# Modulation parts summed four at a time, h made in two halves, rows left unpermuted in a two-layer decoder trunk

## The chip, the cores and the metric

One Trainium2 chip, one of its cores. The metric is device microseconds of one execution of the whole kernel. The kernel is written with hand-placed semaphores: every engine (TensorE "PE", VectorE "DVE", ScalarE "ACT", GpSimd "POOL", and the queue engine SyncE "SP") runs its own list in the order of the code, and waits where the code says so.

## The reference, cut to what matters

```python
for l in range(2):
    mod = silu(c) @ w_ada[l] + b_ada[l]                 # 1024 x 6144; six parts of 1024
    sh_m, sc_m, g_m, sh_f, sc_f, g_f = split(mod, 6)
    h = rmsnorm(x, norm_mix_g[l]) * (1 + sc_m) + sh_m
    if l == 0:                                          # z = h @ w_in, 5 x 512 columns
        u, v, b_gate, c_gate, x_in = split(h @ w_in)
        y = concat(u * (W_s @ norm(v) + b), b_gate * conv3(c_gate * x_in)) @ w_out
    else:                                               # trailing means, 4 channel groups
        y = pool(h) @ w_pool * pool_scale
    x = x + g_m * y
    h = rmsnorm(x, norm_ffn_g[l]) * (1 + sc_f) + sh_f
    x = x + g_f * hier_moe(h)                           # 32 experts, top 2 in one of 4 groups
out = rmsnorm(x, final_norm_g)
```

All is float32, 1024 tokens of 1024 channels. Products are made as three rounded ones (high x high, high x low, low x high), so every large operand exists as a "high" tile (an ACT copy to fp32r) and a "low" tile (the difference, made by DVE or POOL).

## The kernel before, in words

**Front.** The two parts of `mod` that the first h needs are summed first on DVE into `cond_acc0`, and turned into columns by PE (`mod_ready0`). Then h, kept as columns [128 channels, 8 groups k, 1024 tokens], is made group by group: ACT makes `h_hi` (L805), DVE the float32 h in place (L1049) and the low part of the even groups (L1053), POOL the low part of the odd groups (L641), after the low part of the first weight piece (L635).

**Projection.** 16 weight pieces of 128 columns are multiplied with h, each for two halves of the tokens: 32 units of 24 matmuls (`project`, L1508 to L1510), in the order piece 0 half 0, piece 0 half 1, piece 1 half 0, and so on. Units 24 to 31 can only leave their banks when DVE has started on the convolution, and DVE starts on it after the stores of all modulation rows.

**The other ten parts of mod** run beside it. SP loads them in 80 transfers of [128 rows, 1024 columns], 512 KB each, into four buffers; DVE multiplies each by a column of silu(c) and adds it to an accumulator (L1074). After eight of them PE sums the accumulator over the partitions with a matrix of ones (`sum_part`, L1488, put behind the projection unit that `PART_BEHIND` names), and ACT or DVE copies one row out, times a gain where there is one (L1062), for a store to DRAM. Later loads broadcast these rows to all partitions.

**v and out stage.** Eight tiles of v (L1548 to L1550), each followed one tile later by the spatial product (L1561); then the out projection, tile by tile (L1579 to L1581). Its first tile waits for the low parts of `out_w`, five by DVE (L1158) and three by POOL (L667). Per tile follow the residual (L1136, L1137), and two steps behind it on DVE the modulated rows `xn` (L1145, L1147), which PE transposes (L1456) and multiplies with the router weights (L1536).

**Experts** (`moe`, once per layer): 32 blocks of 128 gathered rows. Per block PE does 72 matmuls of 512 columns, 8 transposes of gathered rows (L1456) and 4 of the activation (L1623); DVE makes six low parts (L1307) and `act_rows` (L1317). The weights are loaded with channel d = 8p + k on partition p, so the transposes must deliver the channels in that order. Before, DVE writes `xn` and `act_rows` permuted (the address step between two results is 128 elements), so that each transpose reads 128 neighbours.

**Middle stage** (layer 1's mixer): per tile combine two expert rows (L1408, L1409), modulate (L1422, L1425), pool on PE (L1720, L1723), multiply (L1736), times `grow[0]` and add (L1432, L1433), then the entry rows as above.

## Time and profile before

| what | value |
|---|---|
| median of 3 runs | 1832.71 us (1831.83 to 1834.99) |
| the profiled execution | 1832.13 us, span 1830.3 us |
| busy in the span | PE 90%, DVE 85%, ACT 56%, POOL 25% |
| mean granted TensorE clock | 0.943 |

The span is the time between the first and the last instruction of the profile; 1.8 us lie around it. A busy share is an average over stages with different limits, so the stages are read one at a time.

### The profile page before, as it was taken

The numbers are of one execution on the slowest core, as the hardware profiler recorded it, in microseconds if no ns is written. First come the engines' busy times: TensorE is split into PE (matmuls) and PEld (weight loads), VectorE is DVE, ScalarE is ACT, GpSimd is POOL, SyncE is SP. The second block draws the span as 40 slices with busy tenths as digits, with TensorE's granted clock in tenths as the row PEclk, the third lists the DMA queues.
The fourth block names the chain that finished last, engine by engine and source line by source line (L and its number), as shares of the span: only waits on it lengthen the run. The fifth ranks groups of instructions, "written<-read, shape, count | busy, mean of one in ns | idle before, by whom it ended". The sixth has DMA issues, their size and how long they took to land. (4 is left out here: it accounts for less than half of the span.)

```text
span 1830.3 us, 20029 instructions
## 1 busy us (share of the span) xinstructions
PE 1642.7 (90%) x7847; PEld 1364.1 (75%) x7847; DVE 1554.5 (85%) x1099; ACT 1030.9 (56%) x840; POOL 449.5 (25%) x230
## 2 busy tenths in 40 slices
PE   3799999897699999999999858689999999999980
PEld 3577787686588888888888747678888888888870
DVE  4878685554699999999999859669999999999976
ACT  6221112222477777777777524457777777777742
POOL 1412130430422422323323100012422323222210
PEclk8899999997699999999999979779999999999995
DMA  9699712213699999999999935159999999999947
GB/s 336 202 314 316 270 69 85 85 41 134 239 359 371 384 387 388 386 388 386 383 387 392 387 145 207 58 186 355 385 378 389 390 385 383 385 383 388 390 190 282
DMA packets 125270, 547.62 MB, mean 299 GB/s; under 512 B 24003, under 2 KB 42975, under 8 KB 76021
## 3 DMA queue, kind: packets, MB, share of 16 engines
q1 hardware_dynamic: 91934, 497.98, 72.0%
q0 software_dynamic: 18432, 33.60, 4.9%
q10 hardware_dynamic: 14808, 14.73, 2.4%
q8 instruction: 64, 1.05, 0.2%
q14 instruction: 32, 0.26, 0.0%
HBM read 533.61 MB, written 46.17 MB: 317 GB/s over the span
## 5 line engine op out<-in xcount | busy, mean ns | idle before, releaser
L1307 DVE TENSOR_TENSOR unit_low<-unit,unit_high 128x2048 fp32r<-128x2048 f32 x384 | 856.1, 2283 | 14.2 <-ACT unit_high L919 13.9
L919 ACT ACTIVATE unit_high<-unit 128x2048 fp32r<-128x2048 f32 x384 | 735.5, 1915 | 38.6 <-DMA unit<-in_moe_w_up_dram 12.2
L1604 PE MATMUL ps<-unit_high,block_columns_high 128*128 128x512 f32 x1024 | 406.6, 397 | 8.4 <-DVE block_columns_low L1312 8.4
L714 POOL DMA_INDIRECT expert_rows<-y_out,assignment x64 | 206.0, 3219 | 807.6 <-DVE y_out L1339 794.6
L1606 PE MATMUL ps<-unit_high,block_columns_low 128*128 128x512 f32 x1024 | 400.9, 392 | 0.0
L1605 PE MATMUL ps<-unit_low,block_columns_high 128*128 128x512 f32 x1024 | 400.5, 391 | 0.0
L1604 PEld LDWEIGHTS ps<-unit_high,block_columns_high 128*128 128x128 f32 x1024 | 193.5, 189 | 48.5 <-DVE block_columns_low L1312 10.1
L1606 PEld LDWEIGHTS ps<-unit_high,block_columns_low 128*128 128x128 f32 x1024 | 193.2, 189 | 41.3
L1605 PEld LDWEIGHTS ps<-unit_low,block_columns_high 128*128 128x128 f32 x1024 | 193.5, 189 | 38.6
L1616 PE MATMUL ps<-unit_high,act_columns_high 128*128 128x512 f32 x512 | 206.6, 404 | 9.9 <-DVE unit_low L1307 9.8
L1618 PE MATMUL ps<-unit_high,act_columns_low 128*128 128x512 f32 x512 | 201.4, 393 | 0.0
L1617 PE MATMUL ps<-unit_low,act_columns_high 128*128 128x512 f32 x512 | 200.7, 392 | 0.0
L708 POOL DMA_INDIRECT gathered<-normed_rows,token x64 | 112.4, 1757 | 148.1 <-issue 77.4
L938 ACT ACTIVATE act_columns_high<-ps 128x512 fp32r<-128x512 f32 x64 | 38.3, 599 | 190.0 <-PE ps L1623 190.0
L1074 DVE SCALAR_TENSOR_TENSOR cond_acc<-cond_w,c_act,cond_acc 128x1024 f32<-128x1024 f32 x70 | 111.9, 1598 | 23.5 <-DMA cond_w<-in_w_ada_dram 15.8
L1508 PE MATMUL ps<-h_columns_high,in_w_high 128*128 128x512 f32 x256 | 107.3, 419 | 14.8 <-POOL h_columns_low L641 8.7
L1616 PEld LDWEIGHTS ps<-unit_high,act_columns_high 128*128 128x128 f32 x512 | 97.1, 190 | 28.9 <-issue 10.8
L1618 PEld LDWEIGHTS ps<-unit_high,act_columns_low 128*128 128x128 f32 x512 | 96.9, 189 | 21.0
L1617 PEld LDWEIGHTS ps<-unit_low,act_columns_high 128*128 128x128 f32 x512 | 97.3, 190 | 18.5
L1312 DVE TENSOR_TENSOR block_columns_low<-ps,block_columns_high 128x1024 fp32r<-128x1024 f32 x64 | 78.3, 1224 | 28.7 <-ACT block_columns_high L873 28.5
L1509 PE MATMUL ps<-h_columns_low,in_w_high 128*128 128x512 f32 x256 | 102.1, 399 | 0.0
L1510 PE MATMUL ps<-h_columns_high,in_w_low 128*128 128x512 f32 x256 | 101.9, 398 | 0.0
(216 smaller groups left out, 2022.8 us busy)
## 6 DMA issues: line engine op xcount, KB each, us to landing
unit<-in_moe_w_gate_dram SPq DMA_DIRECT2D x128, 1024.0 KB, 7.6
unit<-in_moe_w_up_dram SPq DMA_DIRECT2D x128, 1024.0 KB, 7.3
unit<-in_moe_w_down_dram SPq DMA_DIRECT2D x128, 1024.0 KB, 8.1
cond_w<-in_w_ada_dram SPq DMA_DIRECT2D x80, 512.0 KB, 5.2
y_in<-expert_rows SPq DMA_DIRECT2D x16, 1024.0 KB, 7.1
x_rows<-in_x_dram SPq DMA_DIRECT2D x8, 1024.0 KB, 9.8
cond_w<-in_w_ada_dram SPq DMA_DIRECT2D x8, 1024.0 KB, 11.1
in_w<-in_w_in_even_dram ACTq DMA_DIRECT2D x12, 512.0 KB, 7.9
```

Of the source, the lines that this page charges most:

```text
L708: g.indirect_dma_start(out=dst[:, :], out_offset=None, in_=xn_dram[l], in_offset=bass.IndirectOffsetOnAxis(ap=index, axis=0), bounds_check ...
L714: g.indirect_dma_start(out=y_dram[l], out_offset=bass.IndirectOffsetOnAxis(ap=index, axis=0), in_=src[:, :], in_offset=None, bounds_check= ...
L919: a.activation(high[k][:, :], raw[i % SLOTS][:, :], ACT.Copy).then_inc(unit_high, 1)
L1074: ch.link(v.scalar_tensor_tensor(out=acc[n % 2][:, :], in0=cond[k % CONDS][:, :], scalar=c_act[:, k:k + 1], in1=acc[n % 2][:, :] if k else ...
L1307: v.tensor_tensor(low[i % SLOTS][:, :], raw[i % SLOTS][:, :], high[k][:, :].bitcast(F32), ALU.subtract)\
L1508: mm(BANK[u % 4], w_hi, h_hi[:, k, tokens], start=k == 0, stop=False)
L1604: mm(dst, xT_hi[:, q, :], high[k][:, cols], start=q == 0, stop=False)
L1605: mm(dst, xT_hi[:, q, :], low[i % SLOTS][:, cols], start=False, stop=False)
L1606: last = mm(dst, xT_lo[:, q, :], high[k][:, cols], start=False, stop=q == KD - 1)
L1616: mm(BANK[2 + half], aT_hi[:, q, :], high[k][:, cols], start=q == 0, stop=False)
L1617: mm(BANK[2 + half], aT_hi[:, q, :], low[i % SLOTS][:, cols], start=False, stop=False)
L1618: last = mm(BANK[2 + half], aT_lo[:, q, :], high[k][:, cols], start=False, stop=q == KF - 1)
```

## The change

1. **Quads.** The ten parts are taken as two groups of four and one of two. A transfer still has 128 partitions of 4 KB, but now partition j*32 + r holds row r of part j (64 rows of two parts in the last group). The accumulator is summed by PE with a matrix `pick` that adds each quarter by itself, so one sum gives four rows. There are three sums (behind units 13, 21, 24), three row operations on DVE and three stores, these by SP; the bias rows are loaded straight into the accumulators, and there are five buffers. silu(c) is made in more layouts by six small loads on ACT's queue at the start. The gain rows of layer 0 (`grow`) are no longer copied out of PSUM but loaded from DRAM.
2. **h in halves.** h is made for tokens 0 to 511 and then for 512 to 1023, by ACT and DVE alone; DVE also makes the low parts of pieces 0 and 1. The first four units are ordered piece 0 and piece 1 for half 0, then both for half 1.
3. **Out stage.** All eight low parts of `out_w` go to DVE; tile 0 has buffers of its own and its high part is made before the last tile of v; its matmuls are ordered so that each low part is used by both halves at once; the last spatial product goes behind tile 0. The entry steps of layer 0 run one tile earlier.
4. **Rows unpermuted.** `xn` and `act_rows` are written as neighbours, and PE's transposes read them with a step of 8 (`strided_to_columns`) or 4 elements.
5. **Middle.** `grow[0]` is multiplied into `pool_w` once (`pool_columns`, on DVE in the third expert block), so the residual is one addition; the loads of expert rows wait for `c_ss` instead of `x_mixed1`.

```diff
+        QUADS = [(0, 2, 4), (1, 0, 4), (1, 4, 2)]
+        QUAD_BEHIND = {13: 0, 21: 1, 24: 2}
+        CONDS = 5
+        ORDER = [(0, 0), (1, 0), (0, 1), (1, 1)] + [(w, half) for w in range(2, PIECES) for half in range(2)]
...
+            def quad_loads(n, i):
+                l, m0, parts = QUADS[n]
+                rows = P // parts
+                for j in range(parts):
+                    sp.dma_start(acc[n][j * rows:j * rows + 1, :], b_ada[l:l + 1, (m0 + j) * D:(m0 + j + 1) * D])\
+                      .then_inc(bias_loaded, 16)
+                for g in range(D // rows):
+                    if i >= CONDS:
+                        sp.wait_ge(cond_used, i - CONDS + 1)
+                    sp.dma_start(cond[i % CONDS][:, :],
+                                 w_ada[l, g * rows:(g + 1) * rows, m0 * D:(m0 + parts) * D]
+                                 .rearrange("r (j d) -> j r d", d=D)).then_inc(cond_loaded[i % CONDS], 16)
...
-            piece_low(0)
-            for k in range(1, KD, 2):
-                pool.wait_ge(h_dve, h_made(k))
-                g.tensor_tensor(h_lo[:, k, :], hT[:, k, :], h_hi[:, k, :].bitcast(F32), ALU.subtract).then_inc(h_pool, 1)
-            for w in range(1, PIECES):
+            for w in range(2, PIECES):
                 piece_low(w)
...
+            def quad_rows(n):
+                parts, one = QUADS[n][2], PLUS_ONE[n]
+                dve.wait_ge(part_summed, n + 1)
+                dve.wait_ge(gain_loaded, 16 * len(GAINS))
+                v.scalar_tensor_tensor(out=mod_rows[n][0:parts, :], in0=ROWS[n % 2][0:parts, :],
+                                       scalar=ident[0:parts, one:one + 1], in1=mod_rows[n][0:parts, :],
+                                       op0=ALU.add, op1=ALU.mult).then_inc(row_out, 1)
...
-                v.tensor_tensor(xn[t % 2][:, :].rearrange("p (k q) -> p q k", q=P),
-                                tmp_row[l][:, :].rearrange("p (q k) -> p q k", k=KD),
-                                b_ffn[l][:, :].rearrange("p (q k) -> p q k", k=KD), ALU.add).then_inc(xn_ready, 1)
+                v.tensor_tensor(xn[t % 2][:, :], tmp_row[l][:, :], b_ffn[l][:, :], ALU.add).then_inc(xn_ready, 1)
...
-                return v.tensor_tensor(act_r[:, :].rearrange("p (k q) -> p q k", q=P),
-                                       BANK[1].rearrange("p (q k) -> p q k", k=KF),
-                                       sig[:, :].rearrange("p (q k) -> p q k", k=KF), ALU.mult)
+                return v.tensor_tensor(act_r[:, :], BANK[1], sig[:, :], ALU.mult)
...
+            def strided_to_columns(dst, src):
+                by_k = src[:, :].rearrange("p (q k) -> p k q", k=KD)
+                for k in range(KD):
+                    last = nc.tensor.transpose(dst[:, k * P:(k + 1) * P], by_k[:, k, :], ident[:, :])
+                return last
...
-                    tmp = y_in[t % YB][:, 0, :]
-                    ch.link(v.tensor_tensor(tmp, PA[1], grow[0][:, :], ALU.mult))
-                    v.tensor_tensor(xr[:, t, :], xr[:, t, :], tmp, ALU.add).then_inc(x_mixed1, 1)
+                    v.tensor_tensor(xr[:, t, :], xr[:, t, :], PA[1], ALU.add).then_inc(x_mixed1, 1)
```

DVE's list where h is made, before (L1049 makes h, L1053 its low part):

```order
L1049 TENSOR_SCALAR h_columns<-h_columns,a_mix,mod_columns 128x1024
L1053 TENSOR_TENSOR h_columns_low<-h_columns,h_columns_high 128x1024
L1049 TENSOR_SCALAR h_columns<-h_columns,a_mix,mod_columns 128x1024 x2
L1053 TENSOR_TENSOR h_columns_low<-h_columns,h_columns_high 128x1024
L1049 TENSOR_SCALAR h_columns<-h_columns,a_mix,mod_columns 128x1024 x2
```

The same place after the change (L1068 makes h, L1060 its low part, L1047 the low part of a weight piece):

```order
L1068 TENSOR_SCALAR h_columns<-h_columns,a_mix,mod_columns 128x512
L1060 TENSOR_TENSOR h_columns_low<-h_columns,h_columns_high 128x512
L1068 TENSOR_SCALAR h_columns<-h_columns,a_mix,mod_columns 128x512
L1060 TENSOR_TENSOR h_columns_low<-h_columns,h_columns_high 128x512 x2
L1047 TENSOR_TENSOR in_w_low_99<-in_w_95,in_w_high_103 128x1024
```

The operations are half as long, all low parts are on DVE, and every other group's h has gone to ACT.

DVE's list between the last tile of v and the first residual, before (the low parts of `out_w` are L1158, the residual L1136 and L1137, the entry rows L1145 and L1147):

```order
L1158 TENSOR_TENSOR out_w_low_113<-out_w_109,out_w_high 128x1024 x2
L1158 TENSOR_TENSOR out_w_low_114<-out_w_110,out_w_high 128x1024 x2
L1158 TENSOR_TENSOR out_w_low_115<-out_w_111,out_w_high 128x1024
L1125 TENSOR_TENSOR gate_tmp<-ps,spatial_bias 128x512
L1127 TENSOR_TENSOR mix_a<-mix_a,gate_tmp 128x4x128
L1136 TENSOR_TENSOR residual_tmp<-ps,gain_row_168 128x1024
L1137 TENSOR_TENSOR x_rows<-x_rows,residual_tmp 128x1024
L1136 TENSOR_TENSOR residual_tmp<-ps,gain_row_168 128x1024
L1137 TENSOR_TENSOR x_rows<-x_rows,residual_tmp 128x1024
L1142 RECIPROCAL rstd<-root_mean_square 128x1
```

And after:

```order
L1178 TENSOR_TENSOR out_w_low_114<-out_w_110,out_w_high 128x1024 x4
L1178 TENSOR_TENSOR out_w_low_115<-out_w_111,out_w_high 128x1024 x2
L1178 TENSOR_TENSOR out_w_low_116<-out_w_112,out_w_high 128x1024
L1178 TENSOR_TENSOR out_w_low_117<-out_w_113,out_w_high 128x1024
L1147 TENSOR_TENSOR gate_tmp<-ps,spatial_bias 128x512
L1149 TENSOR_TENSOR mix_a<-mix_a,gate_tmp 128x4x128
L1158 TENSOR_TENSOR residual_tmp<-ps,gain_row_171 128x1024
L1159 TENSOR_TENSOR x_rows<-x_rows,residual_tmp 128x1024
L1164 RECIPROCAL rstd<-root_mean_square 128x1
```

Eight low parts stand where five stood, and the entry rows follow after one residual instead of two.

## Rows read from the trace of the kernel before

**Rows 1.** The page: busy time by engine

```profile
PE 1642.7 (90%) x7847; PEld 1364.1 (75%) x7847; DVE 1554.5 (85%) x1099; ACT 1030.9 (56%) x840; POOL 449.5 (25%) x230
```

**Rows 2.** Windows: stretch, its length, busy us of each engine, clock, DMA share, GB/s

```profile
704.50:722.20 17.70, 17.70 (x86) 14.75 (x85) 16.66 (x11) 13.29 (x10) 4.18 (x3) 1.00 1.00 391
48.20:67.90 19.70, 10.88 (x25) 6.51 (x26) 19.30 (x13) 5.61 (x6) 13.38 (x5) 0.67 0.40 135
62.90:218.90 156.00, 149.71 (x610) 116.19 (x609) 128.14 (x85) 29.20 (x39) 36.55 (x13) 0.98 0.86 294
313.70:341.80 28.10, 17.86 (x82) 12.44 (x82) 19.95 (x14) 10.55 (x14) 17.75 (x7) 0.88 0.49 187
341.80:429.70 87.90, 87.90 (x442) 74.32 (x441) 43.57 (x33) 19.71 (x35) 27.51 (x14) 1.00 0.09 37
429.70:453.00 23.30, 16.41 (x88) 16.02 (x86) 9.47 (x10) 7.02 (x10) 0.00 (x0) 0.62 0.39 145
1071.50:1151.60 80.10, 62.74 (x428) 57.81 (x428) 74.55 (x71) 31.68 (x54) 1.84 (x2) 0.92 0.47 179
```

**Rows 3.** Timeline, 43 to 67 us: start, length, instruction, what ended the idle time

```profile
43.71 9.15 ACT L805 ACTIVATE h_columns_high<-h_columns,mod_columns,a_mix 128x1024 fp32r<-128x1024 f32 x8
...
48.20 0.77 PE L1508 MATMUL ps<-h_columns_high,in_w_high 128*128 128x512 f32 x1 [6.01 <-DVE h_columns_low L1053]
...
66.43 0.66 PE L1508 MATMUL ps<-h_columns_high,in_w_high 128*128 128x512 f32 x1 [3.14 <-POOL h_columns_low L641]
```

**Rows 4.** Groups of instructions, 62.9 to 218.9 us

```profile
L1074 DVE SCALAR_TENSOR_TENSOR cond_acc<-cond_w,c_act,cond_acc 128x1024 f32<-128x1024 f32 x70 | 111.9, 1598 | 23.5 <-DMA cond_w<-in_w_ada_dram 15.8 <-DVE cond_acc L1074 1.1
L1488 PE MATMUL ps<-cond_acc,ones 128*128 128x512 f32 x36 | 17.6, 613 | 3.1 <-DVEq L1079 3.1
```

**Rows 5.** Timeline of DVE, 216 to 262 us

```profile
217.19 1.28 DVE L1074 SCALAR_TENSOR_TENSOR cond_acc<-cond_w,c_act,cond_acc 128x1024 f32<-128x1024 f32 x1 [0.96 <-DMA cond_w<-in_w_ada_dram]
...
228.25 1.29 DVE L1105 TENSOR_TENSOR conv_in<-ps,conv_in 128x512 f32<-128x512 f32 x2 [8.21 <-DMA mod_rows<-mod_row]
...
261.02 1.29 DVE L1105 TENSOR_TENSOR conv_in<-ps,conv_in 128x512 f32<-128x512 f32 x2
```

**Rows 6.** Timeline of DVE, 314 to 342 us

```profile
314.40 0.69 DVE L1112 TENSOR_REDUCE v_sum_squares<-v_squares 128x8 f32<-128x512 f32 x1 [2.65 <-ACT v_squares L887]
...
318.71 14.43 DVE L1158 TENSOR_TENSOR out_w_low<-out_w,out_w_high 128x1024 fp32r<-128x1024 f32 x5
...
341.78 1.23 DVE L1136 TENSOR_TENSOR residual_tmp<-ps,gain_row 128x1024 f32<-128x1024 f32 x1 [6.94 <-PE ps L1581]
```

**Rows 7.** Timeline of DVE, 440 to 454 us

```profile
440.88 0.16 DVE L1142 RECIPROCAL rstd<-root_mean_square 128x1 f32<-128x1 f32 x1 [4.48 <-ACT root_mean_square L776]
...
453.04 0.46 DVE L1177 TENSOR_TENSOR logits<-ps,router_b 128x288 f32<-128x288 f32 x1 [8.30 <-PE ps L1536]
```

**Rows 8.** Groups of instructions, 1109.8 to 1142 us (three tiles of the middle stage)

```profile
L1720 PE MATMUL ps<-band,h_rows 128*128 128x128 f32 x49 | 11.1, 316 | 2.9 <-DVE h_rows L1425 2.9
L1736 PE MATMUL ps<-pool_w,pooled_columns 128*128 128x256 f32 x48 | 11.1, 384 | 1.1 <-DVE x_rows L1433 1.1
...
L1147 DVE TENSOR_TENSOR xn<-modulate_tmp,ffn_shift_row 128x1024 f32<-128x1024 f32 x4 | 7.8, 1951 | 0.1
...
L1433 DVE TENSOR_TENSOR x_rows<-x_rows,y_in 128x1024 f32<-128x1024 f32 x3 | 3.7, 1225 | 0.1
```

**Rows 9.** Groups of instructions, 600 to 1000 us (expert blocks); the last row: 100 to 330 us

```profile
L1317 DVE TENSOR_TENSOR act_rows<-ps,silu_rows 128x512 f32<-128x512 f32 x23 | 25.4, 1104 | 0.0
...
L1456 PEld LDWEIGHTS ps<-ident,gathered 128*128 128x128 f32 x176 | 20.6, 140 | 2.8
...
L1105 DVE TENSOR_TENSOR conv_in<-ps,conv_in 128x512 f32<-128x512 f32 x8 | 5.2, 688 | 10.5 <-DMA mod_rows<-mod_row 8.2 <-PE ps L1510 2.2
```

**Rows 10.** DMA packets in two stretches: 0.5 to 2.8 us, 600 to 1000 us

```profile
DMA packets 56, 0.01 MB, mean 6 GB/s; under 512 B 28, under 2 KB 56, under 8 KB 56
...
DMA packets 26167, 154.66 MB, mean 387 GB/s; under 512 B 5822, under 2 KB 5822, under 8 KB 8790
```

More of the change, by code:

```diff
@@ L626, in _ @@
             g.sem_inc(consts, 1)
+            for i, tile in enumerate((pick4, pick2)):
+                note(g.memset(tile[:, :], 0.0))
+            for tile in mod_rows:
+                note(g.memset(tile[:, :], 1.0))
+            settle()
+            for parts in (4, 2):
+                for j in range(parts):
+                    rows = P // parts
+                    note(g.memset(pick[parts][j * rows:(j + 1) * rows, j:j + 1], 1.0))
+                settle()
             pool.wait_ge(x_T, NT)
-            for q in range(2):
-                note(g.memset(bias[q][:, :], 0.0))
+            for tile in acc:
+                note(g.memset(tile[:, :], 0.0))
             settle()
@@ L831, in _ @@
-            load_gain(0)
+            for half in range(2):
+                tokens = slice(half * CH, (half + 1) * CH)
+                for b in range(KD // 2):
+                    for k in (2 * b, 2 * b + 1):
+                        a.activation(h_hi[:, k, tokens], hT[:, k, tokens], ACT.Identity, scale=a_m[:, k:k + 1],
+                                     bias=mod_c[:, SH_M, k:k + 1]).then_inc(h_act, 1)
+                    if half == 0 and b == 0:
+                        piece_high(1)
+                    act.wait_ge(h_act, 12 * half + 3 * b + 2)
+                    a.activation(hT[:, k, tokens], hT[:, k, tokens], ACT.Identity, scale=a_m[:, k:k + 1],
+                                 bias=mod_c[:, SH_M, k:k + 1]).then_inc(h_act, 1)
@@ L1088, in conv @@
+            i = 0
+            for n in range(len(QUADS)):
+                i = quad_sum(n, i)
+                if n:
+                    quad_rows(n - 1)
+            quad_rows(len(QUADS) - 1)
             def conv(m):
@@ L1155, in _ @@
                 if k == NT:
-                    for q in LOW_BY_DVE:
+                    for q in range(KD):
                         dve.wait_ge(w_high, out_high(q))
@@ L1368, in moe @@
                     activation_rows(n)
+                    if n == 2:
+                        pool_columns()
                     if n + 1 < n0 + NE:
@@ new lines, in project @@
+                if u >= 4:
+                    done = u - 3
+                    pe.wait_ge(*((proj_kept, done) if done <= 6 * KA else (z_kept, done - 6 * KA)))
+                tokens = slice(half * CH, (half + 1) * CH)
+                for k in range(KD):
+                    if u in (0, 2):
+                        pe.wait_ge(h_low, half * KD + k + 1)
+                    w_hi, w_lo = piece_hi[w % HRING][:, k, :], piece_lo[w % RING][:, k, :]
+                    mm(BANK[u % 4], w_hi, h_hi[:, k, tokens], start=k == 0, stop=False)
+                    mm(BANK[u % 4], w_hi, h_lo[:, k, tokens], start=False, stop=False)
+                    last = mm(BANK[u % 4], w_lo, h_hi[:, k, tokens], start=False, stop=k == KD - 1)
@@ L1538, in entry_logits, with spatial @@
                 last.then_inc(logit_done, 1)
+            def spatial(t):
+                pe.wait_ge(v_ready, t + 1)
+                if t == 0:
+                    pe.wait_ge(ws_masked, 1)
+                else:
+                    pe.wait_ge(ya_ready, t)
+                for h in range(HEADS):
+                    q = (h % 2) * HD
+                    last = mm(PM[q:q + HD, (h // 2) * P:(h // 2 + 1) * P], v_n[t % 2][:, h * HD:(h + 1) * HD],
+                              wsT[:, h, :], start=True, stop=True)
+                last.then_inc(sgu_done, 1)
             pe.wait_ge(w_low, PIECES + 1)
             pe.wait_ge(z_kept, 2 * KA)
-            for k in range(NT + 1):
+            for k in range(NT):
                 if k < NT:
```

383 lines of the change are left out of this document (171 added, 212 removed).

## The prediction

> **What bounds the kernel now.** The page comes first: PE is busy 90% of the span and DVE 85% [rows 1], so no single engine can be named for the whole, and I read windows by stage [rows 2]. The two expert stages are by far the longest. One block there takes 17.70 us with PE busy for all of them, DVE for 16.66, and the DMA engines share 1.00 at 391 GB/s. PE sets the end: 72 matmuls of 512 columns at 0.227 us are 16.3, and twelve transposes of about 0.11 are 1.4. DVE or POOL time saved in a block is worth nothing; PE time added in one counts 64 times. So a gain has to come from the stretches in which PE waits, and the other windows show five: the start of the projection (48.2 to 67.9: PE works 10.88 of 19.7), the end of the modulation, the start of the out stage (313.7 to 341.8: 17.86 of 28.1), the end of the mix loop (429.7 to 453: 16.41 of 23.3 at a granted clock of 0.62) and the middle stage (62.74 of 80.1). Between them PE is full (62.9 to 218.9: 149.7 of 156; 341.8 to 429.7: all 87.9).
>
> The timelines say who is waited for. In the first units it is DVE and then POOL, which makes a low part 3.14 us too late for a unit under way [rows 3]. In the modulation DVE's 70 multiply-adds take 111.9 us (mean 1598 ns, with 23.5 idle, 15.8 of it for transfers), and nine of the ten sums cost PE 17.6 [rows 4]. Then DVE stands 8.21 us for the stores of the rows before the convolution may begin at 228.25; its last operation on a projection unit is at 261.0 [rows 5], and v starts at about 262. In the out stage DVE makes low parts for 14.43 us from 318.7, three more come from POOL, and the first residual waits until 341.78 [rows 6].
>
> **The change, part by part.** All sums are made against the profiled execution: span 1830.3, and 1.8 around it, 1832.1, which is 0.6 under the median of the runs.
>
> *h in halves and ten sums to three.* Operations of half the tokens last some 0.6 to 0.7 us where 1.06 to 1.2 stand now, so unit 0 ends at about 55 and the fourth at about 73 instead of 84.5: 12 us earlier on PE. Seven sums fewer are 7 x 17.6/9 = 13.7 us [rows 4]. Neither counts by itself: PE would merely reach unit 24 earlier, and behind it the third sum waits for the last accumulator. What covers these 26 us is the modulation.
>
> *The pace of the modulation.* DVE has the same 80 multiply-adds and SP moves the same 42 MB. Now they take 62.9 to 218.5. The floor by DVE is 80 x 1.598 = 128 us; by transfers it is the share 0.86 of 156, 134 us. Five buffers instead of four, no store and no row operation between parts, fewer weight pieces in the same time: I take 143, between the floor of 134 and the present 156, from 61 to 204. PE waits there behind unit 24, so its sum starts at once and ends at 206; then 1.2 us for the row operation and about 4.2 for the store: the convolution starts at 211.5 instead of 228.25. But seven units now follow the third sum: 7 x 24 x 0.227 = 38.2, to 244.4, and 2.2 more until the last is copied out (an L1105 is 1.29). v starts at 246.6 instead of 262.0: **-15.4**. With the pace at either end this term runs from -24 to about -2.
>
> *Out stage.* Now 28.1 us lie between 313.7 and the first residual [rows 2, 6]. After: v's last normalization 3.8, the gate 1.4, eight low parts of 1.23, the matmuls of the last one 1.4, and 1.5 for a lower clock: 18. **-10.** That two halves share each low part removes half a tile of PE work from behind the last of them. Nothing covers the three low parts that go from POOL to DVE, they are in the sum: 8 x 1.23 = 9.8 against 14.43 us for five now, which ran beside POOL's (17.75 of the 28.1 us [rows 2]); if DVE keeps the old 2.9 us each, the term is gone (23 instead of 9.8, +3).
>
> *Mix loop and its end.* With the entry rows one tile earlier, one more entry's PE work (1.0 + 1.9) and the last spatial product (1.1) lie inside: up to +5. The tail goes from 23.3 to 15.8, since it now lacks one entry step and its two waits of 4.48 and 8.30 [rows 7] overlap with less: -7.5. **-2.5.**
>
> *Middle.* Three tiles take 32.2 us, 10.73 each, and PE idles 2.9 + 1.1 in them behind DVE [rows 8]. The change takes one 128x1024 operation of 1225 ns and some 0.7 of the permuted write of L1147 (1951 against 1225) from DVE. DVE then needs 8.8 a tile, and PE 10.73 - 4.0/3 = 9.4 becomes the limit. I take 1.0 a tile, eight tiles: **-8**, and -1 in the tail. If DVE's order keeps it on the path the gain is 0; by DVE alone it would be 15.
>
> *Experts.* `act_rows` becomes an unpermuted write: 1104 ns now, 688 for a plain 128x512 sum [rows 9]. 64 x 0.4 us on DVE, hidden by PE (17.70 to 16.66); at the two starts and ends, where PE waits, I take -2. `pool_columns` is one operation of 2048 elements, at most 2.3 us, over twice the slack of one block: +1.
>
> *The transposes with a step.* No row shows one. They are 12 x 64 in the blocks, where PE is full. In a transpose the rows are what is loaded as weights (the identity moves), so the stepped read falls in the weight load. Bounds: nothing, since a load takes 140 ns for 128 columns [rows 9], one column in 1.1 ns, while PE reads moving columns in 227/512 = 0.44 ns each; a read twice as slow would still keep up with the load. The other bound is what a step costs DVE: (1951-1225)/1024 = 0.71 ns an element [rows 8], (1104-688)/512 = 0.81 [rows 9]. At one element per column and partition that is 8 x 128 x 0.71 = 0.73 us a block, x 64 = 47, if only the eight row transposes pay, and 12 x 128 x 0.81 x 64 = 80 if all do. I take nothing: the row of PE is nearer than those of another engine. The Trainium skill, "SBUF — State Buffer", section "Door 1: The DMA port swizzle", says that SBUF is read in short lines and that an access pays for each new one, so that a float32 step of 4 is still free and one of 8 isn't; by it the eight pay and the four of `act_rows` don't, and the sum would be that of the first rival's lower end.
>
> Sum: -15.4 - 10 - 2.5 - 9 - 1 = -37.9, so **1794 us**.
>
> **The rivals.**
> (1) *The step costs PE.* A transpose of 140 ns would become 0.23 us, in each of 64 blocks, with no cover. For: both DVE operations with a step are 60% dearer than plain ones [rows 8, 9]. Against: PE's own pace leaves room. 1794 + 47 = 1841 to 1794 + 80 = 1874: slower than before. It decides from 38/768 = 50 ns a transpose on. Chance 0.19.
> (2) *The quad transfers use few DMA engines.* A transfer now takes four pieces of the source (two in the last group), 32 rows each. For: DMA work isn't always spread over 16. At the start of the kernel three loads of 8, 8 and 12 rows leave 28 rows and just 28 other packets, so a load of fewer than 16 rows seems to run on as many engines as it has rows [rows 10]. Against: the other side has 128 partitions. At 387/16 = 24.2 GB/s an engine [rows 10], four engines move 512 KB in 5.4 us and two in 10.8: 64 x 5.4 + 16 x 10.8 = 520 instead of 143, so the quads end near 580 and the kernel near 2160. The Trainium skill, "DMA: Bandwidth & Descriptors", section "Why a DMA increments its semaphore by 16 and not by 1", has the engine count as the largest divisor up to 16 of both sides' slowest dimensions, which would be this case. Chance 0.15.
> (3) *The pace of the modulation stays at 156 or near it*, because transfers of DVE's and ACT's data share the engines anyway: 1794 + 13, about 1808. Chance 0.10.
>
> **How the numbers follow.** The forecast has 0.52 and (3), which lies inside its range, 0.10; (1) 0.19, (2) 0.15, and 0.04 for anything else, which I split over same and slower. The likeliest one's own range is 1780 to 1809: the pace of the modulation is worth 9 down and 13 up, the middle 7 down and 9 up, not all at once. The range must hold 8 in 10, so it also takes in (1): 1774 to 1876; (2) is left out. A change under 0.2% (3.7 us) can't be told from none here. Faster 0.66, same 0.04, slower 0.30.
>
> **What the profile after would show.** The quad loads landing about 5 us after issue and DVE's multiply-adds at a pace of 1.8 us (three times that: rival 2). PE idle behind unit 24, the convolution from 211, v from 247. The first residual about 18 us after v's last tile. The end of the mix loop near 16 us, the middle stage near 72. An expert block of 17.70 with transposes of 140 ns: if it is 18.4 or more, rival 1 holds. The prediction is wrong if a block is longer, or if the accumulators are ready after 217.

## The result: 2158.2 us, 18% slower

| | median | runs | ratio to before, 95% interval |
|---|---|---|---|
| before | 1832.27 us | 4 (1831.16 to 1834.99) | |
| after | 2158.2 us | 4 (2157.82 to 2158.73) | 1.178 [1.176, 1.180] |

The forecast was 1794, its range 1774 to 1876. The result is the number that rival 2 gives (near 2160). The page of the kernel after (span 2157.0): busy time of PE, the granted TensorE clock and the DMA share in 40 slices, GB/s in the same slices, and the multiply-adds of the modulation.

```profile
PE 1629.6 (76%) x7819; PEld 1365.1 (63%) x7819; DVE 1486.0 (69%) x1108; ACT 1033.4 (48%) x850; POOL 403.0 (19%) x233
PEclk9975865655799969999999999988799999999995
DMA  8432322211122057999999999771499999999976
GB/s 293 132 116 105 121 112 105 79 53 53 68 98 118 40 211 284 346 384 381 389 385 385 384 385 391 295 273 59 172 363 385 385 385 384 385 384 387 384 277 240
...
L1086 DVE SCALAR_TENSOR_TENSOR cond_acc<-cond_w,c_act,cond_acc 128x1024 f32<-128x1024 f32 x80 | 104.8, 1310 | 390.9 <-DMA cond_w<-in_w_ada_dram 390.7
```

PE does slightly less work than before (1629.6 us against 1642.7 [rows 1]) but is busy for 76% of a longer span. One stretch has changed: slices 2 to 11, in which the DMA share is 0.1 to 0.4 and the rate first 105, then 53 GB/s. DVE's 80 multiply-adds take 104.8 us and wait 390.9, nearly all for the transfers of `w_ada`; before it was 111.9 and 23.5 for 70 of them [rows 4]. Windows of the same kernel put a number on both levels: the groups of four parts, then the group of two. Their last columns are the granted clock, the DMA share and GB/s.

```profile
80.00:200.00 120.00, 46.47 (x205) 38.13 (x204) 27.78 (x22) 10.57 (x14) 11.92 (x5) 0.71 0.33 118
390.00:530.00 140.00, 20.42 (x76) 14.04 (x76) 20.14 (x16) 2.14 (x3) 2.39 (x1) 0.57 0.15 58
```

While PE waits its clock falls too (0.71, 0.57). The timeline of DVE around the end of the modulation, the convolution and the out stage shows where the stages now lie:

```profile
559.43 1.28 DVE L1086 SCALAR_TENSOR_TENSOR cond_acc<-cond_w,c_act,cond_acc 128x1024 f32<-128x1024 f32 x1 [8.68 <-DMA cond_w<-in_w_ada_dram]
...
603.21 1.29 DVE L1127 TENSOR_TENSOR conv_in<-ps,conv_in 128x512 f32<-128x512 f32 x2
...
656.61 0.69 DVE L1134 TENSOR_REDUCE v_sum_squares<-v_squares 128x8 f32<-128x512 f32 x1 [2.32 <-ACT v_squares L900]
...
660.64 11.35 DVE L1178 TENSOR_TENSOR out_w_low<-out_w,out_w_high 128x1024 fp32r<-128x1024 f32 x8
676.55 0.69 DVE L1147 TENSOR_TENSOR gate_tmp<-ps,spatial_bias 128x512 f32<-128x512 f32 x1 [4.55 <-PE ps L1576]
677.27 1.36 DVE L1149 TENSOR_TENSOR mix_a<-mix_a,gate_tmp 128x512 f32<-128x512 f32 x1
678.56 1.21 DVE L1158 TENSOR_TENSOR residual_tmp<-ps,gain_row 128x1024 f32<-128x1024 f32 x1
```

The last multiply-add waits 8.68 us for its transfer and ends at 560.7, where it ended at 218.5 before [rows 5]. The last copy of a projection unit starts at 603.2 instead of 261.0 [rows 5]: +342.2. The whole kernel is 326.7 longer, so everything behind has become 15.5 us shorter.

### The profile page after: what moved, and what is told of

It reads as the page before. It is cut to its first block and busy times, and to the rows that moved or that the text cites. A ratio compares the mean times of both kernels' runs of the same rounds, so it can differ in the third digit from the quotient of the medians.

```text
span 2157.0 us, 19987 instructions
## 1 busy us (share of the span) xinstructions
PE 1629.6 (76%) x7819; PEld 1365.1 (63%) x7819; DVE 1486.0 (69%) x1108; ACT 1033.4 (48%) x850; POOL 403.0 (19%) x233
## 5 line engine op out<-in xcount | busy, mean ns | idle before, releaser
L923 ACT ACTIVATE unit_high<-unit 128x2048 fp32r<-128x2048 f32 x384 | 735.5, 1915 | 38.0 <-DMA unit<-in_moe_w_up_dram 14.6
L1086 DVE SCALAR_TENSOR_TENSOR cond_acc<-cond_w,c_act,cond_acc 128x1024 f32<-128x1024 f32 x80 | 104.8, 1310 | 390.9 <-DMA cond_w<-in_w_ada_dram 390.7
L729 POOL DMA_INDIRECT expert_rows<-y_out,assignment x64 | 192.8, 3012 | 824.2 <-DVE y_out L1357 811.0
L1520 PE MATMUL ps<-cond_acc,pick_quarter 128*4 128x512 f32 x8 | 6.8, 1004 | 226.5 <-DVEq L1091 226.5
L658 POOL TENSOR_TENSOR in_w_low<-in_w,in_w_high 128x1024 fp32r<-128x1024 f32 x14 | 34.7, 2479 | 508.0 <-ACT in_w_high L818 508.0
L942 ACT ACTIVATE act_columns_high<-ps 128x512 fp32r<-128x512 f32 x64 | 38.2, 598 | 190.1 <-PE ps L1653 190.1
```

The lines of the kernel that those rows point to most:

```text
L729: g.indirect_dma_start(out=y_dram[l], out_offset=bass.IndirectOffsetOnAxis(ap=index, axis=0), in_=src[:, :], in_offset=None, bounds_check= ...
L923: a.activation(high[k][:, :], raw[i % SLOTS][:, :], ACT.Copy).then_inc(unit_high, 1)
L1086: ch.link(v.scalar_tensor_tensor(out=acc[n][:, :], in0=cond[i % CONDS][:, :], scalar=c_of[parts][:, g:g + 1], in1=acc[n][:, :], op0=ALU.mu ...
```

## The experiments

Theory A: a transfer runs on only as many DMA engines as its source has pieces at the outermost level, 4 in the groups of four and 2 in the last. Five transfers in flight add nothing (0.26 of all engines at 105 GB/s between 330 and 380 us), so they must be the same engines each time; no view shows which. Rivals: B, the destination by quarters or the source's row distance of 24 KB is slow in itself; C, what counts is how many transfers are in flight. Each table row is against runs of the kernel before on the same chip.

| kernel | median us | ratio to before, 95% interval |
|---|---|---|
| e1 split | 1853.3 | 1.0107 [1.0092, 1.0123] |
| e2 rows outer | 1799.9 | 0.9813 [0.9800, 0.9827] |
| e3 e2, permuted | 1802.5 | 0.9823 [0.9809, 0.9836] |
| e4 eight rows | 1881.2 | 1.0258 [1.0242, 1.0274] |
| e5 e2, sums later | 1796.8 | 0.9799 [0.9776, 0.9822] |
| e6 e2, pool after | 1802.3 | 0.9826 [0.9810, 0.9841] |
| e7 e2, lows first | 1797.4 | 0.9795 [0.9780, 0.9811] |
| e8 v low by DVE | 1789.5 | 0.9758 [0.9745, 0.9771] |
| e9 convolution early | 1781.0 | 0.9715 [0.9702, 0.9728] |
| e10 before, v low by DVE | 1834.6 | 1.0000 [0.9991, 1.0010] |
| e11 e2, ten sums | 1799.4 | 0.9811 [0.9792, 0.9830] |
| e12 e9, ten sums | 1795.3 | 0.9785 [0.9772, 0.9799] |

### e1: one transfer made four

```diff
-                    sp.dma_start(cond[i % CONDS][:, :],
-                                 w_ada[l, g * rows:(g + 1) * rows, m0 * D:(m0 + parts) * D]
-                                 .rearrange("r (j d) -> j r d", d=D)).then_inc(cond_loaded[i % CONDS], 16)
+                    for j in range(parts):
+                        sp.dma_start(cond[i % CONDS][j * rows:(j + 1) * rows, :],
+                                     w_ada[l, g * rows:(g + 1) * rows, (m0 + j) * D:(m0 + j + 1) * D])\
+                          .then_inc(cond_loaded[i % CONDS], 16)
```

> The changed kernel with each quad transfer issued as four (last group: two) transfers, one per part, 32 (64) rows to 32 (64) partitions; buffers, sums and layout stay. Rival B (the destination of 4 KB on each of 128 partitions by quarters, or the source rows 24 KB apart, is slow whatever the shape): nothing changes, 2150 to 2160 us at 105 GB/s.

1853.3 us: rival B is out, since source rows, destination and layout are the same, and 305 us are gone. But it missed theory A's 1800 by 53 us, and the reason is read below, beside e4.

### e2: the same bytes with rows outermost, in one transfer

Row r of part j goes to partition 4r + j instead of 32j + r. The columns of silu(c) and the summing matrix follow.

```diff
                     sp.dma_start(cond[i % CONDS][:, :],
                                  w_ada[l, g * rows:(g + 1) * rows, m0 * D:(m0 + parts) * D]
-                                 .rearrange("r (j d) -> j r d", d=D)).then_inc(cond_loaded[i % CONDS], 16)
+                                 .rearrange("r (j d) -> r j d", d=D)).then_inc(cond_loaded[i % CONDS], 16)
...
+            for parts in (4, 2):
+                ch.link(v.tensor_reduce(out=pick[parts][:, :], in_=ident[:, :].rearrange("p (r j) -> p j r", j=parts),
+                                        axis=AX.X, op=ALU.add))
```

> The changed kernel with partition 4*r + j (2*r + j) instead of 32*j + r for row r of part j, so that one transfer has 32 (64) pieces of 16 KB (8 KB) outermost; silu(c) and the summing matrix laid out to match, one bias load a group. Still one transfer per buffer. Theory A: all engines, no issue load on SP, 1790 to 1805 us. Rival B: stays near 2158. Rival C (only the number of transfers in flight counts, each has few engines): the split version is fast and this one stays near 2158.

1799.9 us. Rival C is out: it is still one transfer for each buffer. The order of two dimensions is worth 358 us. What else had to follow the new layout (bias loads and the copies of silu(c)) moves the start of the projection by 1 us only, from 46.02 to 45.07.

### e4: in the groups of four as many and as large transfers as e1, with 8 pieces outermost

In place of e2's one transfer for a buffer:

```diff
+                    for s in range(4):
+                        n_r = rows // 4
+                        sp.dma_start(cond[i % CONDS][s * 32:(s + 1) * 32, :],
+                                     w_ada[l, g * rows + s * n_r:g * rows + (s + 1) * n_r, m0 * D:(m0 + parts) * D]
+                                     .rearrange("r (j d) -> r j d", d=D)).then_inc(cond_loaded[i % CONDS], 16)
```

> e2_rows_outer with each 512 KB transfer issued as four of 128 KB: in the groups of four parts each has 8 pieces of 16 KB outermost, in the last group 16 of 8 KB. As many and as large transfers as in e1_split, but with 8 pieces outermost in place of 32. Theory A (pieces at the outermost level set the number of engines): 8 of 16 engines work in the groups of four, a DMA share near 0.5 and at most 8 x 24.2 = 194 GB/s; with the fixed cost that e1_split showed (8 KB an engine at 243 instead of 387 GB/s, 0.2 us for each transfer) 150 GB/s: 1860 to 1915 us. Rival (the size and number of transfers set the pace): as e1_split, 1853 us, share 0.9, 243 GB/s.

1881.2 us, inside theory A's 1860 to 1915; the rival had 1853. The windows from 80 us on, of e4, of e1 and of e2 (the last column but one is the DMA share, the last is GB/s):

```profile
80.00:200.00 120.00, 92.51 (x394) 73.71 (x393) 57.87 (x41) 17.16 (x24) 19.33 (x8) 0.89 0.60 214
```
```profile
80.00:200.00 120.00, 94.93 (x402) 75.32 (x400) 70.78 (x47) 19.16 (x26) 23.03 (x9) 0.91 1.06 242
```
```profile
80.00:190.00 110.00, 107.36 (x465) 85.82 (x465) 98.98 (x66) 20.94 (x29) 27.04 (x10) 1.00 0.97 346
```

With 8 pieces the engines are busy for 0.60 of the time, and 0.5 in most slices between 70 and 200 us; in the changed kernel it was 0.33 with 4 pieces and 0.15 with 2 (the shares include the loads of the weight pieces, which use all engines). This is theory A's staircase: 53, 105, about 205 GB/s, then all. Each step is about 26 GB/s for one piece. The last group of e4 has transfers of 16 pieces: its share is 0.85 between 245 and 281 us, with up to 243 GB/s, as in e1. The Trainium skill, "DMA: Bandwidth & Descriptors", section "Why a DMA increments its semaphore by 16 and not by 1", has it as a rule, the largest divisor up to 16 of both sides' slowest dimensions; the shapes here agree: 2, 4, 8, 16 and more.

The windows also show why e1 missed: its engines are busy all the time (1.06) at 242 GB/s, so small transfers cost engine time. The packets of e1 and of e2 between 70 and 200 us:

```profile
DMA packets 19759, 31.56 MB, mean 243 GB/s; under 512 B 3367, under 2 KB 13315, under 8 KB 19752
```
```profile
DMA packets 22787, 44.59 MB, mean 343 GB/s; under 512 B 1373, under 2 KB 13423, under 8 KB 22781
```

At 387 GB/s [rows 10] 31.56 MB are 81 of 130 us. The other 49 us on 16 engines, over e1's 208 quad transfers in this stretch, are 3.8 engine-us each, or 0.24 us on each engine. That is an estimate and an upper bound, since weight pieces and other loads lie in it too.

### e3: the stepped transposes undone

```diff
-                v.tensor_tensor(xn[t % 2][:, :], tmp_row[l][:, :], b_ffn[l][:, :], ALU.add).then_inc(xn_ready, 1)
+                v.tensor_tensor(xn[t % 2][:, :].rearrange("p (k q) -> p q k", q=P),
+                                tmp_row[l][:, :].rearrange("p (q k) -> p q k", k=KD),
+                                b_ffn[l][:, :].rearrange("p (q k) -> p q k", k=KD), ALU.add).then_inc(xn_ready, 1)
```

(and `act_rows` and both transposes accordingly, on e2)

> e2_rows_outer with change 4 undone: xn and act_rows permuted by DVE, all transposes read neighbours. Theory A (the step costs PE's weight loads 48 and 64 ns each, hidden but for 0.06 us a block, and saves DVE 0.7 us a tile in the middle stage, where DVE is on the path): weight loads back to 140 ns, blocks 17.70 instead of 17.755 (-2 to -4 us), middle stage and mix loop 4 to 8 us longer; 1 to 6 us slower than e2_rows_outer. Rival (the DVE saving is off the path in the middle too): 2 to 4 us faster than e2_rows_outer.

2.5 us slower than e2 at the medians, with overlapping intervals; the rival's 2 to 4 us faster did not come. The middle stage is 3.5 us longer in e3's profile, but under e6 it is shown to differ by more than that between profiles without any edit, so the size of DVE's part stays open. Groups of weight loads in the expert blocks, first of the kernel after, then of e3:

```profile
L1489 PEld LDWEIGHTS ps<-ident,gathered 128*128 128x128 f32 x184 | 23.8, 188 | 1.9
L1653 PEld LDWEIGHTS ps<-ident,act_rows 128*128 128x128 f32 x92 | 14.7, 204 | 1.6
```
```profile
L1498 PEld LDWEIGHTS ps<-ident,gathered 128*128 128x128 f32 x177 | 20.7, 140 | 2.8
L1663 PEld LDWEIGHTS ps<-ident,act_rows 128*128 128x128 f32 x88 | 11.0, 141 | 2.9
```

The step does cost PE: 48 ns a load at a step of 8, 63 ns at a step of 4. Of the 8 x 48 + 4 x 63 = 636 ns a block only 60 appear: the blocks follow each other at 17.75 us with the step and at 17.69 without it (e10, which has the blocks of the kernel before, shows 17.73, so a part of the 60 may be something else). The loads mostly run beside matmuls. The Trainium skill, "SBUF — State Buffer", section "Door 1: The DMA port swizzle", has a step of 4 free and one of 8 not; in this load both cost, the smaller step more, and here the measurement decides.

### e5: the second and third sum later

```diff
-        QUAD_BEHIND = {13: 0, 21: 1, 24: 2}
+        QUAD_BEHIND = {13: 0, 22: 1, 26: 2}
```

> e2_rows_outer with the second and third sum behind units 22 and 26 instead of 21 and 24, nothing else. There PE stands 3.0 us and 8.7 us for its accumulators, and v starts 8 units after the third sum. Theory (PE's remaining units, not DVE's convolution, set the start of v): PE does units 25 and 26 in the time in which it stood, v starts 7 to 10 us earlier, 1790 to 1793 us. Rival (the convolution, four channel groups of about 6 us after the sum, is next): it starts 4 us later, and the time falls by 0 to 3 us.

1796.8 us, 3.1 less than e2 with a spread of 10 us: the rival's size, but not by its reasoning alone. From the last multiply-add to the start of v the profiles show 36.6 us instead of 44.6, which is what the theory wanted; but in e5's profile the multiply-adds end 5.3 us later than in e2's (206.2 against 200.9). In the other profiles of versions built on e2 that end lies between 200.3 and 202.9 us with the sums where e2 has them, and between 202.7 and 206.0 with the later sums, so part of it may be a price of the edit; that isn't settled. And PE, which now has less left to do, waits for the convolution, first in PE's timeline, then in those of DVE and POOL:

```profile
242.88 0.76 PE L1594 MATMUL ps<-v_w_high,h_columns_high 128*128 128x512 f32 x1 [4.66 <-DVE conv_in L1132]
```
```profile
222.90 11.24 DVE L1119 SCALAR_TENSOR_TENSOR conv_out<-conv_in,vector_columns,conv_out 128x1023 f32<-128x1023 f32 x2
```
```profile
223.23 9.82 POOL L659 TENSOR_TENSOR v_w_low<-v_w,v_w_high 128x4096 fp32r<-128x4096 f32 x1 [3.56 <-ACT v_w_high L845]
```

And the next pair on DVE:

```profile
237.54 2.60 DVE L1119 SCALAR_TENSOR_TENSOR conv_out<-conv_in,vector_columns,conv_out 128x1023 f32<-128x1023 f32 x2
```

The same pair of DVE operations takes 2.60 us, and 11.24 us beside one POOL operation of 9.82. The kernel before has it too (13.27 us, from 240.44), hidden so far.

### e10 and e8: who is held up by POOL's long operation, and when it matters

```diff
-            g.tensor_tensor(v_lo[:, :, :], v_w[:, :, :], v_hi[:, :, :].bitcast(F32), ALU.subtract).then_inc(w_low, 1)
...
+                if m == 1:
+                    dve.wait_ge(w_high, PIECES + 1)
+                    v.tensor_tensor(v_lo[:, :, :], v_w[:, :, :], v_hi[:, :, :].bitcast(F32), ALU.subtract)\
+                     .then_inc(v_low, 1)
```

On the kernel before:

> The kernel before with one edit: the low part of v's weights by DVE behind the second channel group instead of by POOL. Its convolution has the same pair of operations of 13.27 us for 2.6. Theory P (PE's seven units behind the last sum, 38 us of gapless work, set the start of v, as the prediction had it): the pair shrinks, v starts when it did, same within 1.5 us. Theory D (the held-up convolution sets it): 6 us faster.

Ratio 1.0000 in 12 runs: theory P. There PE has seven units to do behind the last sum and works through them without a gap, and they set the start of v. The pair shrinks from 13.27 to 4.64 us (it still meets a POOL operation of 2.62), and all that v gains is the 0.92 us that PE had waited for DVE. On e2 with the edits of e5 and e7:

> e2_rows_outer with the edits of e5_sums_later and e7_lows_first, and the low part of v's weights made by DVE behind the second channel group of the convolution instead of by POOL. In e5_sums_later two convolution operations of 1.3 us take 11.2 us together while POOL runs its one operation of 9.8 us, and PE then stands 5.7 us for the convolution before v. Theory (DVE is held up by POOL's operation): the pair takes 2.6 us, DVE adds one operation of 4.6 us, v starts 4 to 5 us earlier than in e5_sums_later; with the 2.5 us of e7_lows_first 1788 to 1791 us. Rival (DVE waits there for something else): the pair stays near 11 us and the 4.6 us come on top, 1797 to 1802 us.

1789.5 us, as expected. The timelines of DVE and of PE in e8:

```profile
219.38 2.60 DVE L1115 SCALAR_TENSOR_TENSOR conv_out<-conv_in,vector_columns,conv_out 128x1023 f32<-128x1023 f32 x2
222.02 1.23 DVE L1118 TENSOR_TENSOR mix_b<-mix_b,conv_out 128x1024 f32<-128x1024 f32 x1
223.28 4.42 DVE L1133 TENSOR_TENSOR v_w_low<-v_w,v_w_high 128x4096 fp32r<-128x4096 f32 x1
```
```profile
235.06 0.47 PE L1594 MATMUL ps<-v_w_high,h_columns_high 128*128 128x512 f32 x1 [0.36 <-DVE conv_in L1128]
```

DVE makes in 4.42 us what POOL made in 9.82 while DVE stood. PE waits 0.36 us before v instead of 4.66 (the 5.7 us of the expectation are PE's wait at the third sum, 5.70, read as this one). From the last multiply-add to v it is 32.3 us instead of 36.6. So the edit that is worth nothing in one kernel is worth 4 to 5 us in the next (7.3 at the medians, with e7's edit in it), once PE's units no longer cover it.

### e7: low parts of `out_w` ahead of the last normalization

```diff
+                if k == NT - 1:
+                    for q in range(KD):
+                        dve.wait_ge(w_high, out_high(q))
+                        v.tensor_tensor(out_lo[q], out_w[q], out_hi[:, q, :].bitcast(F32), ALU.subtract)\
+                         .then_inc(out_low, 1)
                 if k < NT:
                     v_norm(k)
```

(and on ACT the eight high parts, accordingly; on e2)

> e2_rows_outer with the eight low parts of out_w (and on ACT the eight high parts) ahead of the normalization of v's last tile. PE stands 5.1 us for the first low part and then runs its first matmuls at the lower clock (0.43 us each instead of 0.23). Theory (the first low part sets the start of the out stage): PE starts 3 us earlier, 1795 to 1798 us. Rival (the last spatial product, which now waits for the late normalization, takes it back): same or up to 3 us slower, 1799 to 1803.

1797.4 us, 2.5 less than e2, intervals overlapping. The timelines of PE at the start of the out stage, of e2 and of e7:

```profile
302.91 0.77 PE L1612 MATMUL ps<-out_w_high,mix_high_first 128*128 128x512 f32 x1 [5.09 <-DVE out_w_low L1183]
...
303.90 0.63 PE L1614 MATMUL ps<-out_w_high,mix_low_first 128*128 128x512 f32 x1
304.33 0.63 PE L1612 MATMUL ps<-out_w_high,mix_high_first 128*128 128x512 f32 x1
...
316.70 1.09 PE L1582 MATMUL ps<-spatial_wT,v_normed 128*64 128x128 f32 x16
```
```profile
299.33 0.47 PE L1611 MATMUL ps<-out_w_high,mix_high_first 128*128 128x512 f32 x1 [2.01 <-DVE out_w_low L1180]
...
311.59 1.09 PE L1581 MATMUL ps<-spatial_wT,v_normed 128*64 128x128 f32 x16 [1.09 <-DVE mix_a L1153]
```

In e2 PE stands 5.09 us, and its matmuls then follow at 0.43 us instead of 0.23, the lower of its two levels. In e7 it stands 2.01, stays at the higher one, and is 5.1 us ahead at the last spatial product. The first residual follows v's start after 69.2 us instead of 74.3. Of these 5 us the medians show half, and the profiles nearly none: e7's middle stage took 98.8 us and e2's 94.4, without an edit there (see e6).

### e6: the multiplication of `pool_w` behind the last block

```diff
-                    if n == 2:
-                        pool_columns()
...
             moe(0)
+            pool_columns()
```

> e2_rows_outer with the multiplication of pool_w by the gain row moved from the third expert block to behind the last, where DVE and PE both stand some 20 us for expert rows. Theory (its 2.28 us in front of block_columns_low delay the block: 21.6 instead of 17.75 us): 3.8 us less, 1796 us. Rival (the long third block only takes up a wait that the start of the stage has anyway, as the two long blocks of the kernel before): 0 to 1 us less.

1802.3 us, 2.4 more than e2: inconclusive, and not the 3.8 less that was expected. The profiles show why the whole time can't settle it. The third block falls from 19.94 to 17.76 us, and the first three together from 57.5 to 55.3: 2.2 us, the length of the operation. Against that the multiply-adds end 2.0 us later in e6's profile (202.9), PE stands 21.3 instead of 19.9 us at the start of the middle stage, and the middle stage, which no edit touches, takes 98.7 instead of 94.4. Windows of that stage, e2 then e6:

```profile
1055.30:1149.70 94.40, 80.31 (x560) 75.65 (x561) 71.34 (x93) 39.28 (x63) 1.84 (x2) 0.92 0.37 138
```
```profile
1056.60:1155.30 98.70, 84.62 (x561) 79.81 (x561) 71.04 (x93) 39.27 (x63) 1.84 (x2) 0.86 0.35 133
```

The granted clock is 0.92 in one and 0.86 in the other. PE's last groups of the stage, again e2 then e6:

```profile
1135.32 1.16 PE L1494 MATMUL ps<-ident,xn 128*128 128x128 f32 x8 [0.88 <-DVE xn L1174]
1136.32 3.66 PE L1570 MATMUL ps<-router_w,h_tile_columns 128*128 128x36 f32 x32
```
```profile
1137.09 1.82 PE L1493 MATMUL ps<-ident,xn 128*128 128x128 f32 x8 [0.89 <-DVE xn L1174]
1138.70 6.88 PE L1569 MATMUL ps<-router_w,h_tile_columns 128*128 128x36 f32 x32
```

After the same wait the same 32 matmuls take 3.66 us at one level and 6.88 at the other. In the profiles of all versions built on e2 this stage lies between 94.3 and 98.8 us; what decides it isn't settled. A difference of 4 us between two versions is therefore read by stages, not from the whole time.

### e9: the convolution before the stores

Each of DVE's waits was asked what it protects. The convolution's scratch tile lies only where the first group's rows lay, so only the first store has to be done.

```diff
-            dve.wait_ge(row_stored, 16 * len(QUADS))
+            dve.wait_ge(row_0_stored, 16)
...
+                if m == 1:
+                    quad_rows(len(QUADS) - 1)
...
-        QUAD_BEHIND = {13: 0, 22: 1, 26: 2}
+        QUAD_BEHIND = {13: 0, 22: 1, 27: 2}
```

(on e8; v's weights are loaded over the transfer buffers, and so earlier)

> e8_v_low_dve, and the convolution no longer waits for the stores of the second and third group (it only writes over the tile of the first one); the third row operation goes behind its second channel group, the third sum behind unit 27, and v's weights lie where the transfer buffers were, so that their load waits for those alone. Theory (PE then does all 32 units without standing, and the convolution runs beside them): PE's 6.1 us stand at the third sum is gone and the sum runs at full clock, v starts near 232 us, 6 to 9 us less than e8_v_low_dve: 1780 to 1785 us. Rival (DVE's list is next: 201 us, four groups of 6 us, 4.6 us and 1.3 us are 231, and every wait adds): 0 to 4 us less than e8_v_low_dve.

1781.0 us, 8.5 less than e8, clear of noise and of the size that the theory gave. Its timelines of DVE and PE:

```profile
206.28 1.27 DVE L1104 SCALAR_TENSOR_TENSOR mod_rows_of<-ps,ident,mod_rows_of 4x1024 f32<-4x1024 f32 x1 [0.32 <-DVE cond_acc L1091]
207.49 1.27 DVE L1131 TENSOR_TENSOR conv_in<-ps,conv_in 128x512 f32<-128x512 f32 x2
...
232.71 1.29 DVE L1131 TENSOR_TENSOR conv_in<-ps,conv_in 128x512 f32<-128x512 f32 x2
```
```profile
234.15 0.66 PE L1598 MATMUL ps<-v_w_high,h_columns_high 128*128 128x512 f32 x1 [2.33 <-DVE conv_in L1131]
```

The first copy of a unit follows the second row operation at once, where the kernel before waited 8.21 us [rows 5], and DVE then works without a gap up to v. From the last multiply-add to v it is 28.2 us instead of 32.3: the edit is seen to give 4.1. Not all of the 8.5 is shown to be its own. In these profiles v starts only 0.9 us earlier than in e8, because the multiply-adds end 3.2 us later, and 4.5 of the 5.8 us between the two profiles lie in the middle stage (94.3 against 98.8), where nothing was changed. PE's wait for DVE shows that DVE's list comes last here, by 2.33 us, as the rival had it. This is the fastest kernel of the study, 2.8% below the one before.

### e11 and e12: is PE's saving in the projection covered?

```diff
-                for half in range(2):
+                for half in range(2 * {0: 5, 1: 4, 2: 1}[n]):
+                    half %= 2
```

> e2_rows_outer with the first group's sum made five times over and the second's four times, so that PE makes ten sums as before (seven more, about 1.9 us each at full clock, 13 us). The output is unchanged. Theory (the prediction's: PE's saving in the projection is covered by the pace of the modulation, since PE stands 3.0 and 8.7 us for its accumulators): 0 to 3 us slower, 1800 to 1803 us, and PE's wait at the third sum near 0. Rival (PE sets the start of v as well): 10 to 13 us slower, 1810 to 1813 us.

> The same ten sums in e9_conv_early, where PE has no wait between the first units and v. Theory (there PE's list is the path): 10 to 13 us slower, 1791 to 1794 us. Rival (DVE's list is the path there, and PE only happens to have no idle time): 0 to 4 us slower, 1781 to 1785 us.

Seven more sums, 1.88 us each and so 13.2 in all, change nothing in e2 (1799.4 against 1799.9). PE stands 11.1 us for its accumulators in e2 and not at all in e11, and its third sum takes 1.88 us there instead of 3.57, at the higher clock: together 12.8. In e9 the same sums cost 14.3 us (1795.3 against 1781.0), slightly more than the theory's 10 to 13. In the profiles v starts 8.2 us later; the other 3.6 of 11.8 us lie behind that, most of them in the middle stage. Both theories hold in this sense: the cover is real in e2, and in e9 only the 2.33 us before v are left of it.

## Why the prediction was wrong, by its own steps

**The step that failed** is "The pace of the modulation": "SP moves the same 42 MB", with 134 us as the floor for the transfers and 143 taken. Bytes and packet size were equal, but not the shape, and the price was carried over from transfers with 128 rows outermost to one with 4 or 2. The accumulators were ready at 560.7 us, not 204. Rival 2 had the mechanism: 5.4 and 10.8 us a transfer and a quad end near 580. The timeline shows 560.7, since the rates were 105 and 53 GB/s, not 97 and 48. That its 2160 is so near the 2158 is in part luck: by its own terms 520 instead of 143 us give 1794 + 377 = 2171. What was wrong is its chance of 0.15. The row behind it, 28 packets for 28 rows [rows 10], was direct evidence from this trace, and the counter-argument (the other side has 128 partitions) had no row at all. A cliff of 364 us with a row for it and none against it deserved the larger chance, and the range should have been built on it. The chances don't add up either: faster is 0.52 + 0.10 = 0.62, not 0.66, and the two slow rivals alone are 0.34, not 0.30.

The other steps can be read in the kernel after (everything behind v) and in e2, in which the modulation has the pace that the forecast took. Differences to the kernel before, us; v starts at 262.5 before, 604.7 after and 245.6 in e2.

| step | forecast | after | e2 |
|---|---|---|---|
| start of v | -15.4 | +342.2 | -16.9 |
| v's last reduction to first residual | -10 | -5.4 | -5.0 |
| first residual to the routing's first matmul | -2.5 | -6.9 | -6.9 |
| experts of layer 0 | -1 | +4.8 | +4.4 |
| middle stage | -9 | -8.5 | -10.7 |
| layer 1's experts and end | 0 | +0.5 | +0.2 |
| sum | -37.9 | +326.7 | -34.9 |

- *h in halves, ten sums to three, "what covers these 26 us is the modulation":* right, with its size. In e2 the last matmul of the fourth unit starts at 71.2 us instead of 85.0 (forecast 73 and 84.5), and e11 shows that sums are free there. PE stands 8.49 us for the third accumulator.
- *Pace 143 and the start of the convolution at 211.5:* in e2 the multiply-adds end at 200.9 and the convolution starts at 207.5. DVE's 80 multiply-adds take 124 of some 139 us there (mean 1550 ns) and wait only 1.5 us for transfers, so the pace is DVE's, though the DMA share is 0.93 too. The forecast took the transfers for the nearer floor. The seven units behind the third sum set the start of v in e2, with 0.92 us of waiting for DVE at their end, as e10 shows for the kernel before. (Their end is 206 + 38.2 = 244.2 in the forecast's own numbers, not 244.4.)
- *Out stage, -10:* half of it. The eight low parts took 11.35 us, 1.42 each where 1.23 was taken; five had taken 14.43 before. PE stood 5.09 us for the first of them, its next matmuls ran at the lower clock, and the last gate (0.69 + 1.36 us) now lies between tile 0 and its residual, with 4.55 us of waiting for the spatial product: 6.6 us behind the low parts, where 1.4 + 1.5 had been taken. The prediction had the gate ahead of the low parts. The mix loop and its end gave 4.4 us more than taken, so that the two together are -12.3 against -12.5: two misses that cancel.
- *Middle, -8 and -1:* right. The permuted write fell from 1951 to 1225 ns, and PE became the limit (80.3 us of e2's 94.4, DVE 71.3). That e2 gained 2.2 us more than the kernel after goes with its granted clock in this stage, 0.92 against 0.89.
- *Experts:* mis-sized by 6 us in layer 0. `pool_columns` was taken to cost 1 us. Its 2.28 us stand ahead of the block's low part: in the kernel after the third block takes 21.6 us instead of 17.75 and the first three together 59.1 instead of 55.6; in e2 they take 57.5. The steps add at most 0.06 us a block, 2 us in 31, and the 2 us that were to come from the starts and ends of the stages did not come. That `act_rows` fell from 1104 to 682 ns gained nothing.
- *Transposes with a step, taken at 0:* right for the time, not in its reason. The stepped read does not keep up with the load (140 ns become 188 and 204); but the load has cover, and at most 0.06 of 0.64 us a block shows.

The change itself is sound: with two dimensions of one view exchanged, and the layout that follows from it, it is 1.9% faster, 6 us from its forecast.

## What to carry to other kernels

When a transfer's shape changes and its bytes don't, its old duration proves nothing: look which dimension is outermost in its source, and keep at least 16 pieces there; splitting into small transfers mends that at a price of its own. Before an operation is shortened, find what else starts the next stage at nearly the same time (PE's seven units, the convolution, the stores): the same edit was worth 0 and 4 to 5 us in two versions, and seven sums 0 and 14. Of each wait ask what it protects: a wait on all stores guarded one reused tile, DVE stood 8.21 us in it, and its removal is seen to give 4.1 us. Where versions differ by a few microseconds, compare their stages: here one untouched stage alone varied by 4.5.

## What the runs showed of the hardware that was not expected

- The number of pieces at the outermost level decided the rate: 53 GB/s with 2, 105 with 4, about 205 with 8 (a share of 0.5), and 346 with 32 or 64 in transfers of 512 KB. Five transfers in flight added nothing with 2 or 4 pieces.
- Transfers of 128 KB with 32 rows kept all engines busy at 242 GB/s; those of 512 KB moved 346 GB/s at a share of 0.97.
- Two DVE operations that take 2.60 us took 11.24 us beside a POOL operation of 9.82 us, 13.27 beside 9.05 and the end of one of 2.60 (e2), and 4.64 beside 2.62 alone (e10). DVE does POOL's long operation in 4.42 us.
- A weight load of 128 fp32 columns took 140 ns from neighbours, 188 with a step of 8 elements and 204 with a step of 4.
- After a stand of 5.09 us PE's matmuls followed at 0.43 us, after one of 2.01 us at 0.23. But the same 32 small matmuls took 3.66 us in one version and 6.88 in another after waits of 0.88 and 0.89 us, and a stage of 94 us became one of 99 by the granted clock, 0.92 against 0.86.
